# A convolution stage whose projection reads the tokens in phase order

## The chip, the cores and the metric

The kernel runs on the 8 cores of one Trainium2 chip. Each core handles one prompt stream of 2,048 tokens and two short streams of 32 tokens, 2,112 rows of 1,024 features, which lie in 17 tiles of 128 rows (the last has 64). The cores exchange nothing. The metric is the device time of the slowest core in microseconds. The stretches below are counted from the start of the span of core 4, the slowest in the profiled execution.

## What is computed

One layer of a streaming encoder: half an FFN, a mixing layer, attention over 256 memory tokens, a second half FFN, and a last norm. The change touches the mixing layer's first part, the convolution group:

```python
z = rms_norm(x, w['mix_norm']) @ w['w_in']
c_val, c_gate, hq, hf, hi, hg = jnp.split(z, SPLITS, axis=-1)   # 512 columns each
# conv group
u = c_val * jax.nn.sigmoid(c_gate)
u_ext = jnp.concatenate([buf, u], axis=1)                       # 30 rows of history ahead
y = depthwise_conv(u_ext, w_dw, width 31) + b_dw                # causal, per channel
y = jax.nn.silu(layer_norm(y, ln_g, ln_b))                      # over the 512 channels
```

`y` (called `ymc` in the kernel) later joins the output of the HGRN2 group, a gated recurrence with four heads, in one output projection. The last 30 rows of `u_ext` are an output too.

## The kernel before, in words

**Order of the work.** Every engine has its instruction list written out by hand, and semaphores alone tie the lists together. Nothing is planned at run time: a wait on one engine holds back all that stands behind it on that engine. The stages are FFN 1, convolution, HGRN2 (`h_slot(u)`, u from -7 to 16), attention, FFN 2. The recurrence needs its first projections some slots ahead, so `h_slot(-7)` to `h_slot(-2)` are woven into the tail of the convolution stage. This weave is called the seam.

**The convolution stage.** Tokens come in four blocks of 512 (b = 0 to 3), and a block of 64 for the short streams (b = 4). For each block:

- `norm_T` (TensorE, L697) transposes normed tiles (`xnb`, VectorE, L1544, `mix_scale`) eight times 128x128, and ScalarE copies the result to `xgC` (L1201, `mix_copy`). ScalarE's squares (L1196) and GpSimd's roots (L522, L525) feed `mix_scale`.
- `pairs(b)` projects: for each of four channel blocks `cc`, eight matmuls of 512 columns for the value (L812) and eight for the gate (L818); the weight is the stationary operand, the tokens stream. ScalarE takes the tanh of the gate (L1296). VectorE forms (tanh + 1) * value, twice the GLU result, in `glu` (L1657).
- The convolution works on four phases of the tokens (token 4n + f has phase f). `glu` reads the bank in token order and writes `ustg` by phase, neighbouring outputs 256 bytes apart. When the block's four products are there, SyncE issues 16 transfers (L406) that spread `ustg` over the partitions of `ubuf`, phases in the place of channels. There is one `ustg`: the products of block b wait for the transfers of block b-1.
- `halo(b)` (GpSimd, L602) copies the last 8 columns of the preceding `ubuf`.
- `conv_unit(b, j)` (TensorE, L845 and L849): 36 matmuls with tables in `toep`, two banks in turn. `conv_evict` (VectorE, L1678) adds the bias and puts the result into `acc`. After four of them come `ln_stats` (L1688, L1692), `ln_root` on GpSimd (L594, L596), and `ln_scale` (L1700), which writes `yh`.
- `y_T(b, q)` (TensorE, L794) transposes `yh` back, 8 times 128x128 for two channel blocks, into a bf16 view of bank 7 in phase order. `ymc_out` (ScalarE, L1320) applies gain, bias and Silu; it writes `ymc` in token order, so neighbouring outputs are 8 bytes apart. The one bank makes `y_T` wait for the preceding `ymc_out`.

**What sets the order around the change.** On TensorE, `norm_T(n)` waits for the copy of tile n-1. On ScalarE that copy stands behind the tanh of the next channel block, which waits for the next pair of TensorE:

```python
tanh_gate(b, 0)
sq(0)
tanh_gate(b, 1)
cp(0)
```

On GpSimd the roots of the LayerNorm stand behind `halo`, which waits for transfers. In the HGRN2 slots ScalarE takes Ln and Exp, then Silu and Tanh, with a table load at each switch; the Silu of slot u+1 waits for VectorE's `h_qkd`.

## Time and profile before

| | us |
|---|---|
| runs shown: median (lowest, highest) of 3 | 1694.27 (1691.13, 1713.08) |
| profiled execution, its own time | 1693.68 |
| its span on core 4 (all cores: 1681.5 to 1692.0) | 1692.0 |
| convolution stage with seam, 548.82 to 748.60 us | 199.8 |

TensorE is busy for 90% of the whole span (1530.8 us). The chain of waits runs through TensorE for 82% of it, so what matters in a stretch is where TensorE stands still and at which clock it works. In the line of tenths the FFN stages read 9 throughout; the convolution stage and the seam read 7 and 8. The stage begins with the first projection of block 0 and ends where slot -1 begins, with the transposes of line 936. Names: `ps_ta` to `ps_tg` are PSUM banks 1 to 7, `ps_tT` is bank 0, `sb_xres` is the residual stream, whose tiles are reused for weights. A group of eight matmuls reads 1.89 us in the timeline, though the next group begins 1.73 us after it: the last one's drain overlaps.

### The profile page before, as it was taken

What the parts mean: (1) busy time and instruction counts of PE and PEld (TensorE: products, weight loads), DVE (VectorE), ACT (ScalarE), POOL (GpSimd) and SP (SyncE); (2) the same over time, 40 slices, a digit from 0 to 9 for tenths busy, and PEclk for the clock granted to TensorE, in tenths of its full rate; (3) what the DMA queues carried; (4) which work ended last, traced back from release to release, by engine and by line L of the source; (5) the groups of instructions that cost most, each with busy time, mean ns of one, the idle gap of its engine ahead of it and who ended that gap; (6) DMA issues with size and microseconds to landing.
All of it is one profiled execution on the core that took longest, in us unless ns stands there. A gap on an engine that the chain in (4) does not pass through costs nothing.

```text
span 1692.0 us, 26691 instructions; the slowest of 8 cores (1681.5 to 1692.0 us)
## 1 busy us (share of the span) xinstructions
PE 1530.8 (90%) x9252; PEld 803.2 (47%) x9396; DVE 848.3 (50%) x1286; ACT 559.6 (33%) x1087; POOL 199.0 (12%) x312
## 2 busy tenths in 40 slices
PE   4899999999999678789998678888999999999996
PEld 2454544444545345644444345555455454444543
DVE  2454334444557556446665435566453434453447
ACT  4431111111122333487765536543531111111133
POOL 4210000000000210311111111010310000000012
PEclk9999999999999899899998789998999999999998
DMA  9925033543313852472222340041504020431014
GB/s 191 219 49 88 7 50 69 94 75 56 57 57 125 167 99 75 139 117 88 107 106 92 133 137 1 13 54 23 75 14 75 1 38 1 75 56 20 1 50 156
DMA packets 81394, 129.11 MB, mean 76 GB/s; under 512 B 15195, under 2 KB 52955, under 8 KB 80241
## 3 DMA queue, kind: packets, MB, share of 16 engines
q0 software_dynamic: 47248, 52.58, 21.5%
q1 hardware_dynamic: 34017, 74.83, 13.0%
q8 instruction: 79, 1.29, 0.3%
q14 instruction: 50, 0.41, 0.1%
HBM read 143.74 MB, written 34.00 MB: 105 GB/s over the span
## 4 chain that ended last, share of the span: by engine, by line
PE 82%; DVE 4%; issue 4%; ACT 4%; DMA 3%; SPq 1%; POOL 1%; DVEq 0%; POOLq 0%; ACTq 0%
PE ps_ta L737 9%; PE ps_tc L748 9%; PE ps_tb L737 9%; PE ps_td L748 9%; PE ps_tg L769 6%; PE ps_tf L769 6%; PE ps_te L769 6%; DMA sb_wu_f<-w1u 2%; PE ps_tT L697 2%; PE ps_tc L913 2%; PE ps_ta L913 1%; PE ps_ta L1121 1%; PE ps_tb L926 1%; PE ps_tc L1013 1%; PE ps_tc L926 1%
## 5 line engine op out<-in xcount | busy, mean ns | idle before, releaser
L1250 ACT ACTIVATE sb_sg_f<-ps_ta 128x512 f32<-128x512 f32 (+2 forms) x110 | 57.5, 523 | 403.1 <-PE ps_ta L737 401.8
L1582 DVE TENSOR_TENSOR sb_hT_f<-sb_sg_f,ps_tc 128x512 bf16<-128x512 f32 (+2 forms) x110 | 65.4, 594 | 237.9 <-PE ps_tc L748 226.5
L737 PE MATMUL ps_ta<-sb_xnT_f,sb_wg_f 128*128 128x512 bf16 (+2 forms) x866 | 176.9, 346 | 6.4 <-ACT sb_xnT_f L1201 4.1
L748 PE MATMUL ps_tc<-sb_xnT_f,sb_wu_f 128*128 128x512 bf16 (+2 forms) x875 | 175.7, 343 | 2.5 <-DMA sb_wu_f<-w1u 1.9
L1582 DVE TENSOR_TENSOR sb_hT_f<-sb_sg_f,ps_td 128x512 bf16<-128x512 f32 (+2 forms) x110 | 65.3, 594 | 219.2 <-PE ps_td L748 219.2
L748 PE MATMUL ps_td<-sb_xnT_f,sb_wu_f 128*128 128x512 bf16 (+2 forms) x869 | 174.3, 341 | 0.6
L737 PE MATMUL ps_tb<-sb_xnT_f,sb_wg_f 128*128 128x512 bf16 (+2 forms) x859 | 173.8, 341 | 1.1
L1250 ACT ACTIVATE sb_sg_f<-ps_tb 128x512 f32<-128x512 f32 (+2 forms) x110 | 57.4, 522 | 218.5 <-PE ps_tb L737 216.2
L769 PE MATMUL ps_tg<-sb_wd_f,sb_hT_f 128*128 128x512 bf16 (+1 forms) x485 | 127.1, 379 | 2.7 <-DVE sb_xres L1622 1.8
L769 PE MATMUL ps_tf<-sb_wd_f,sb_hT_f 128*128 128x512 bf16 (+1 forms) x490 | 128.0, 379 | 1.3 <-DVE sb_xres L1622 0.3
L769 PE MATMUL ps_te<-sb_wd_f,sb_hT_f 128*128 128x512 bf16 (+1 forms) x486 | 127.5, 379 | 1.8 <-DVE sb_xres L1622 1.0
L697 PE MATMUL ps_tT<-sb_idb,sb_xnb 128*128 128x128 bf16 (+1 forms) x560 | 46.7, 232 | 83.8 <-DVE sb_xnb L1544 47.6
L737 PEld LDWEIGHTS ps_ta<-sb_xnT_f,sb_wg_f 128*128 128x128 bf16 x880 | 83.0, 99 | 82.6 <-issue 12.4
L748 PEld LDWEIGHTS ps_tc<-sb_xnT_f,sb_wu_f 128*128 128x128 bf16 x880 | 84.0, 98 | 77.9 <-issue 5.6
L748 PEld LDWEIGHTS ps_td<-sb_xnT_f,sb_wu_f 128*128 128x128 bf16 x880 | 83.5, 98 | 72.3
L737 PEld LDWEIGHTS ps_tb<-sb_xnT_f,sb_wg_f 128*128 128x128 bf16 x880 | 83.3, 98 | 71.8
L1544 DVE SCALAR_TENSOR_TENSOR sb_xnb<-sb_xres,sb_rstd,sb_gb 128x1024 bf16<-128x1024 f32 (+1 forms) x68 | 88.3, 1302 | 41.3 <-POOL sb_rstd L525 28.9
L1622 DVE SCALAR_TENSOR_TENSOR sb_xres<-ps_tf,sb_xres 128x512 f32<-128x512 f32 (+1 forms) x136 | 93.7, 689 | 21.9 <-DVE sb_xres L1622 11.0
L1622 DVE SCALAR_TENSOR_TENSOR sb_xres<-ps_te,sb_xres 128x512 f32<-128x512 f32 (+1 forms) x136 | 93.7, 689 | 21.8 <-PE ps_te L769 10.8
L1622 DVE SCALAR_TENSOR_TENSOR sb_xres<-ps_tg,sb_xres 128x512 f32<-128x512 f32 (+1 forms) x136 | 93.6, 688 | 21.3 <-PE ps_tg L769 11.9
L1196 ACT ACTIVATE sb_sqj<-sb_xres 128x1024 bf16<-128x1024 f32 (+1 forms) x85 | 90.1, 1060 | 35.2 <-DVE sb_xres L1622 23.3
L522 POOL TENSOR_SCALAR sb_ss<-sb_ss 128x1 f32<-128x1 f32 (+1 forms) x85 | 40.3, 474 | 485.5 <-ACT sb_sqj L1196 484.0
(286 smaller groups left out, 2055.3 us busy)
## 6 DMA issues: line engine op xcount, KB each, us to landing
sb_xres<-x1d SPq DMA_DIRECT2D x16, 512.0 KB, 3.3
y_out<-sb_yb SPq DMA_DIRECT2D x16, 512.0 KB, 2.7
x2d<-sb_xres SPq DMA_DIRECT2D x14, 512.0 KB, 2.6
...
```

The costliest lines, as they stand in the source:

```text
L522: e.tensor_scalar(out=ss[0:rows, t:t + 1], in0=ss[0:rows, t:t + 1], scalar1=EPS, scalar2=None, op0=ALU.add).then_inc(s_ms, 1)
L697: mm = e.transpose(out=BF[:, k * 128:k * 128 + rows], in_=xnb[n % 2][0:rows, k * 128:(k + 1) * 128], identity=idb[0:rows, 0:rows])
L737: mm = e.matmul(pg[u % 2][:, 0:n], lhsT=wgs[s][:, k, fi * 128:(fi + 1) * 128], rhs=xnT[b][:, k, :], start=(k == 0), stop=(k == KC - 1))
L748: mm = e.matmul(pu[u % 2][:, 0:n], lhsT=wus[s][:, k, fi * 128:(fi + 1) * 128], rhs=xnT[b][:, k, :], start=(k == 0), stop=(k == KC - 1))
L769: mm = e.matmul(pd[d % 3][0:rows, :], lhsT=hT[i % 2][:, fi, ti * 128:ti * 128 + rows], rhs=wds[s][:, fi, dh * 512:(dh + 1) * 512], start=( ...
L913: mm = e.matmul(bank[0:rows, :], lhsT=lhs, rhs=win[part][:, k, :], start=(k == 0), stop=(k == KC - 1))
L926: mm = e.matmul(bank[:, 0:n], lhsT=win[part][:, k, h * 128:(h + 1) * 128], rhs=xg[:, k, 0:n], start=(k == 0), stop=(k == KC - 1))
L1196: e.activation(out=sqj[0:rows, :], in_=xres[0:rows, t, :], func=AF.Square, scale=1.0 / 32.0, accum_out=ss[0:rows, t:t + 1]).then_inc(s_sq, 1)
L1250: e.activation(out=sg[u % 2][:, 0:n], in_=pg[u % 2][:, 0:n], func=AF.Silu).then_inc(s_sg, 1)
L1544: e.scalar_tensor_tensor(out=xnb[n % 2][0:rows, :], in0=xres[0:rows, t, :], scalar=rstd[0:rows, t:t + 1], in1=gb[0:rows, :], op0=ALU.mult, ...
L1582: e.tensor_tensor(out=hT[i % 2][:, fi, 0:n], in0=sg[u % 2][:, 0:n], in1=pu[u % 2][:, 0:n], op=ALU.mult).then_inc(s_h, 1)
L1622: e.scalar_tensor_tensor(out=xres[0:rows, t, dh * 512:(dh + 1) * 512], in0=pd[d % 3][0:rows, :], scalar=0.5, in1=xres[0:rows, t, dh * 512: ...
```

## The change

- **Phase order at the source.** `pairs` streams the tokens with stride four (`"p (n f) -> p f n"`): the banks hold the block by phase, 4 x 128. `glu` then reads and writes contiguously. The small `uext` copy takes phase columns 120 to 127.
- **Three staging buffers.** Block 1 uses the residual's tile 7, block 3 tile 11, blocks 0 and 2 the old one. The wait of `glu` on the preceding block's transfers goes; block 2 waits for those of block 0. Since window weights live in tiles 6, 7 and 8 to 11, `win_load(3)` moves behind `halo(2)`, and GpSimd's folds of the gains into `wout` (0 to 3) are spread: folds 2 and 3 wait for all transfers of block 3.
- **LayerNorm transposes per channel block.** `y_T(b, cc)` is four matmuls with the identity as the streaming operand that write fp32 with stride four into bank 7, so the bank is in token order. `ymc_out` reads and writes 512 contiguous columns, one instruction per channel block. They stand between convolution units.
- **ScalarE's loop.** The copy of a tile comes directly behind the tanh of the same channel block.
- **VectorE's loop.** The scaling for the next block's first tile moves to the end of the block.
- **New seam.** The order of `pairs(4)`, the units of blocks 2 to 4, `y_T` and `h_slot` is new on TensorE, ScalarE and VectorE. On SyncE the load of `rstP` moves ahead of the short streams' 16 transfers, and the gains and `w_out` loads ahead of block 3's 16 transfers.

**ScalarE, the first two channel blocks of the stage** (tanh into `sb_tnc`, square from `sb_xres`, copy into `sb_xgC`), before:

```order
L1296 ACTIVATE sb_tnc<-ps_tc 128x512
L1196 ACTIVATE sb_sqj,sb_ss<-sb_xres 128x1024
L1296 ACTIVATE sb_tnc<-ps_td 128x512
L1201 COPY sb_xgC<-ps_tT 128x8x128
L1196 ACTIVATE sb_sqj,sb_ss<-sb_xres 128x1024
L1296 ACTIVATE sb_tnc<-ps_tc 128x512
L1201 COPY sb_xgC<-ps_tT 128x8x128
```

and now:

```order
L1328 ACTIVATE sb_tnc<-ps_tc 128x512
L1233 COPY sb_xgC<-ps_tT 128x8x128
L1228 ACTIVATE sb_sqj,sb_ss<-sb_xres 128x1024
L1328 ACTIVATE sb_tnc<-ps_td 128x512
L1233 COPY sb_xgC<-ps_tT 128x8x128
L1228 ACTIVATE sb_sqj,sb_ss<-sb_xres 128x1024
L1328 ACTIVATE sb_tnc<-ps_tc 128x512
```

The copy moved ahead of the square, and ahead of the next tanh.

**VectorE in the seam**, from the first recurrence operation on `sb_gc` on (`sb_acc` is `conv_evict`, `sb_bst` and `sb_bag` the statistics, `sb_yh` `ln_scale`, `sb_fgt` the forget gate), before:

```order
L1806 SCALAR_TENSOR_TENSOR sb_gc<-sb_rstP,sb_gc 128x512
L1798 TENSOR_SCALAR sb_fgt<-sb_fgt,sb_fc 128x512
L1678 TENSOR_TENSOR sb_acc<-ps_te,sb_cbB 128x4x4x32
L1678 TENSOR_TENSOR sb_acc<-ps_tf,sb_cbB 128x4x4x32
L1688 BN_STATS sb_bst<-sb_acc 128x6 x4
L1692 BN_AGGR sb_bag<-sb_bst 128x2 x4
L1816 TENSOR_TENSOR sb_xres<-sb_qs,sb_eg 128x512
L1821 SCALAR_TENSOR_TENSOR sb_xres<-sb_fgt,sb_gc 128x512
L1806 SCALAR_TENSOR_TENSOR sb_gc<-sb_rstP,sb_gc 128x512
L1798 TENSOR_SCALAR sb_fgt<-sb_fgt,sb_fc 128x512
L1700 TENSOR_SCALAR sb_yh<-sb_acc,sb_bag,sb_lrs 128x512 x4
L1678 TENSOR_TENSOR sb_acc<-ps_te,sb_cbB 16x4x4x32
L1678 TENSOR_TENSOR sb_acc<-ps_tf,sb_cbB 16x4x4x32
```

and now:

```order
L1844 SCALAR_TENSOR_TENSOR sb_gc<-sb_rstP,sb_gc 128x512
L1836 TENSOR_SCALAR sb_fgt<-sb_fgt,sb_fc 128x512
L1714 TENSOR_TENSOR sb_acc<-ps_tf,sb_cbB 128x4x4x32
L1724 BN_STATS sb_bst<-sb_acc 128x6 x4
L1728 BN_AGGR sb_bag<-sb_bst 128x2 x4
L1854 TENSOR_TENSOR sb_xres<-sb_qs,sb_eg 128x512
L1859 SCALAR_TENSOR_TENSOR sb_xres<-sb_fgt,sb_gc 128x512
L1844 SCALAR_TENSOR_TENSOR sb_gc<-sb_rstP,sb_gc 128x512
L1836 TENSOR_SCALAR sb_fgt<-sb_fgt,sb_fc 128x512
L1736 TENSOR_SCALAR sb_yh<-sb_acc,sb_bag,sb_lrs 128x512 x4
L1714 TENSOR_TENSOR sb_acc<-ps_te,sb_cbB 128x4x4x32
L1714 TENSOR_TENSOR sb_acc<-ps_tf,sb_cbB 128x4x4x32
L1714 TENSOR_TENSOR sb_acc<-ps_te,sb_cbB 128x4x4x32
```

In both the scaling `sb_yh` stands behind the slot's gate work. Before it belonged to block 3, now to block 2, and the evictions of block 3 follow it; the same pattern then repeats for block 3 and for block 4.

**GpSimd, blocks 1 and 2** (L590 is `win_load`, `sb_lrs` the LayerNorm roots, `sb_rstd` the norm's), before:

```order
L522 TENSOR_SCALAR sb_ss<-sb_ss 128x1
L525 TENSOR_TENSOR sb_rstd<-sb_ss,sb_mhalf 128x1
L602 COPY sb_ubuf<-sb_ubuf 128x16x8
L594 TENSOR_SCALAR sb_lrs<-sb_bag 128x4
L596 TENSOR_TENSOR sb_lrs<-sb_lrs,sb_mhalf 128x4
L619 DMA sb_xres<-w_out 128x4x1024
L522 TENSOR_SCALAR sb_ss<-sb_ss 64x1
```

and now:

```order
L522 TENSOR_SCALAR sb_ss<-sb_ss 128x1
L525 TENSOR_TENSOR sb_rstd<-sb_ss,sb_mhalf 128x1
L602 COPY sb_ubuf<-sb_ubuf 128x16x8
L590 DMA sb_xres<-w_in 128x8x512
L594 TENSOR_SCALAR sb_lrs<-sb_bag 128x4
L596 TENSOR_TENSOR sb_lrs<-sb_lrs,sb_mhalf 128x4
L619 DMA sb_xres<-w_out 128x4x1024
```

A weight load came between `halo(2)` and the first LayerNorm roots.

```diff
@@ -172,16 +172,18 @@
...
-        ustg = at(67072, "ustg", [128, 4, 4, 128], BF16)
+        ustg0 = at(67072, "ustg", [128, 4, 4, 128], BF16)
+        ustg = [ustg0] + [xres[:, t, :].bitcast(BF16).rearrange("p (c f n) -> p c f n", c=4, f=4) for t in (7, 11)]
+        USTG = [0, 1, 0, 2]
...
@@ -404,7 +405,7 @@
...
-                                    in_=ustg[cq * 32:(cq + 1) * 32, :, p, :]).then_inc(l_ub[b % 2], 16)
+                                    in_=ustg[USTG[b]][cq * 32:(cq + 1) * 32, :, p, :]).then_inc(l_ub[b % 2], 16)
                 if b < 3:
                     xg_store(b + 1)
@@ -414,20 +415,19 @@
...
                     w.wait_ge(s_cg, 12)
                     xg_load(0)
-            gain(NBATT, n_xattn)
-            w.wait_ge(t_x1[4], 32)
-            w.wait_ge(t_x1[3], 16)
-            for h in range(3):
-                e.dma_start(out=xr[h], in_=w_out[512 + h * 128:640 + h * 128, :]).then_inc(l_wog[h], 16)
-            w.wait_ge(s_cg, 16)
+                    gain(NBATT, n_xattn)
+                    w.wait_ge(t_x1[4], 32)
+                    w.wait_ge(t_x1[3], 16)
+                    for h in range(3):
+                        e.dma_start(out=xr[h], in_=w_out[512 + h * 128:640 + h * 128, :]).then_inc(l_wog[h], 16)
+            w.wait_ge(s_cg, 20)
+            e.dma_start(out=rstP[:], in_=rst64_d).then_inc(l_rst, 16)
@@ -610,9 +610,9 @@
             w.wait_ge(t_x1[1], 16)
             w.wait_ge(s_xn, NBMIX + 8)
             win_load(2, 1)
-            win_load(3, 1)
             rstds(NBMIX, 12, 16)
             halo(2)
+            win_load(3, 1)
...
@@ -620,11 +620,16 @@
             halo(3)
             ln_root(1, 128)
-            ln_root(2, 128)
             w.wait_ge(l_sm, 64)
-            for h in range(4):
+
+            def fold(h):
                 w.wait_ge(l_wog[h % 3], 16 * (h // 3 + 1))
+                if h >= 2:
+                    w.wait_ge(l_ub[1], 512)
                 e.tensor_scalar(out=wout[:, 4 + h, :], in0=xr[h % 3], scalar1=gn[:, h:h + 1], scalar2=None, op0=ALU.mult).then_inc(s_wog, 1)
+
+            fold(0)
...
@@ -643,14 +648,17 @@
...
+            fold(2)
+            ln_root(2, 128)
             egl_copy(0)
             ln_root(3, 128)
+            fold(3)
             egl_copy(1)
...
@@ -782,25 +790,35 @@
-            def y_T(b, q):
-                z = 2 * b + q
-                rows = 128 if b < 4 else 16
+            def y_T(b, cc):
                 w.wait_ge(s_yh, 4 * b + 4)
-                w.wait_ge(s_ymc, 2 * z)
+                w.wait_ge(s_ymc, 4 * b + cc)
                 w.wait_ge(s_hc, 2)
-                for cl in range(2):
-                    cc = 2 * q + cl
+                for p in range(4):
+                    mm = e.matmul(B7[:, :].rearrange("q (n f) -> q f n", f=4)[:, p, :], lhsT=yh[:, p, cc * 128:(cc + 1) * 128], rhs=idb[:],
+                                  start=True, stop=True)
+                mm.then_inc(s_yT, 1)
+
...
-            def pairs(b):
+            def pairs(b, ccs):
...
-                for cc in range(4):
+
+                def src(x, k, n):
+                    return x[:, k, :].rearrange("p (n f) -> p f n", f=4) if n == 512 else x[:, k, 0:n]
+
+                for cc in ccs:
                     i = 4 * b + cc
...
-                        mm = e.matmul((B1, B2)[i % 2][:, 0:n], lhsT=winc[0][:, k, cc * 128:(cc + 1) * 128], rhs=xg[:, k, 0:n],
+                        mm = e.matmul((B1, B2)[i % 2][:, 0:n], lhsT=winc[0][:, k, cc * 128:(cc + 1) * 128], rhs=src(xg, k, n),
...
-                    if b >= 2 and cc % 2 == 1:
-                        y_T(b - 2, cc // 2)
...
             def conv():
-                for b in range(4):
-                    pairs(b)
+                for b in range(3):
+                    pairs(b, range(4))
+                    if b >= 2:
+                        y_T(b - 2, 0)
                     if b >= 1:
                         for j in range(4):
                             conv_unit(b - 1, j)
+                            if b >= 2 and j < 3:
+                                y_T(b - 2, j + 1)
@@ -1157,24 +1177,36 @@
             ffn(0)
             conv()
-            pairs(4)
+            pairs(3, range(4))
+            y_T(1, 0)
+            pairs(4, (0, 1))
+            conv_unit(2, 0)
+            y_T(1, 1)
+            pairs(4, (2, 3))
+            y_T(1, 2)
             h_slot(-7)
-            conv_unit(3, 0)
-            conv_unit(3, 1)
+            y_T(1, 3)
+            conv_unit(2, 1)
+            conv_unit(2, 2)
             h_slot(-6)
-            conv_unit(3, 2)
-            conv_unit(3, 3)
+            conv_unit(2, 3)
             h_slot(-5)
             for j in range(4):
-                conv_unit(4, j)
+                conv_unit(3, j)
+                y_T(2, j)
             h_slot(-4)
+            conv_unit(4, 0)
             y_T(3, 0)
+            conv_unit(4, 1)
+            y_T(3, 1)
+            conv_unit(4, 2)
             conv_out(0)
-            y_T(3, 1)
+            y_T(3, 2)
+            conv_unit(4, 3)
+            y_T(3, 3)
...
@@ -1304,21 +1336,17 @@
...
-            def ymc_out(b, q):
-                z = 2 * b + q
+            def ymc_out(b, cc):
+                w.wait_ge(s_yT, 4 * b + cc + 1)
...
+                e.activation(out=ymc[:, cc, 512 * b:512 * b + 512], in_=B7[:, :], func=AF.Silu,
+                             bias=clb[:, cc:cc + 1], scale=clg[:, cc:cc + 1]).then_inc(s_ymc, 1)
...
-                tanh_gate(b, 0)
-                sq(0)
-                tanh_gate(b, 1)
-                cp(0)
-                sq(1)
-                tanh_gate(b, 2)
-                cp(1)
-                if b >= 2:
-                    ymc_out(b - 2, 0)
-                sq(2)
-                tanh_gate(b, 3)
-                cp(2)
-                sq(3)
-                cp(3)
-                if b >= 2:
-                    ymc_out(b - 2, 1)
+                for cc in range(4):
+                    tanh_gate(b, cc)
+                    cp(cc)
+                    sq(cc)
+                if b == 2:
+                    for cc in range(4):
+                        ymc_out(0, cc)
@@ -1649,14 +1678,21 @@
...
-                    if b >= 1:
-                        w.wait_ge(l_ub[(b - 1) % 2], 256 * ((b - 1) // 2 + 1))
+                    if b == 1:
+                        w.wait_ge(t_x1[1], 16)
+                        w.wait_ge(s_xn, NBMIX + 8)
+                    if b == 2:
+                        w.wait_ge(l_ub[0], 256)
-                    e.scalar_tensor_tensor(out=ustg[:, cc, :, :].rearrange("p f n -> p n f"),
-                                           in0=tn[:, :].rearrange("p (n f) -> p n f", f=4), scalar=1.0,
-                                           in1=bank[:, :].rearrange("p (n f) -> p n f", f=4), op0=ALU.add, op1=ALU.mult).then_inc(s_cu, 1)
+                    e.scalar_tensor_tensor(out=ustg[USTG[b]][:, cc, :, :].rearrange("p f n -> p (f n)"), in0=tn[:, :], scalar=1.0,
+                                           in1=bank[:, :], op0=ALU.add, op1=ALU.mult).then_inc(s_cu, 1)
...
             def conv_slot(b):
-                mix_scale(4 * b + 4)
+                if b == 0:
...
                 glu(b, 3)
-                if 1 <= b < 4:
+                mix_scale(4 * b + 8)
+                if 1 <= b < 3:
                     for j in range(4):
                         conv_evict(b - 1, j)
```

## Rows read from the trace of the kernel before

**Rows 1.** Spans and granted clock by core (span, mean granted TensorE clock).

```profile
core 4: 1692.0 us, clock 0.965
```

**Rows 2.** Waits of TensorE, 548 to 749 us (total, times, longest).

```profile
PE ps_tT L697 <- ACT sb_xgC L1201: 12.5, 7, 1.8
PE ps_tT L697 <- DVE sb_xnb L1544: 10.8, 2, 8.2
PE ps_tg L794 <- DVE sb_yh L1700: 10.6, 3, 6.9
PE ps_tg L794 <- ACT sb_ymc L1320: 8.3, 3, 5.1
PE ps_te L845 <- DVE sb_acc L1678: 2.9, 1, 2.9
```

**Rows 3.** Stretches: length, busy (instructions) per engine, PEclk, DMA share, GB/s.

```profile
548.00:749.00 201.00, 151.82 (x1370) 95.53 (x1383) 108.32 (x152) 84.44 (x114) 41.32 (x51) 0.89 0.56 121
587.00:595.00 8.00, 6.72 (x23) 2.94 (x24) 3.56 (x3) 0.33 (x1) 1.61 (x4) 0.60 1.04 124
622.00:631.00 9.00, 6.85 (x30) 3.27 (x32) 4.55 (x3) 1.98 (x3) 0.00 (x0) 0.69 0.49 91
655.00:661.00 6.00, 5.73 (x26) 2.95 (x28) 2.23 (x1) 0.10 (x1) 0.00 (x0) 0.72 0.33 124
680.00:691.00 11.00, 7.53 (x62) 5.10 (x64) 1.66 (x12) 6.11 (x7) 3.84 (x2) 0.59 0.88 282
712.00:718.00 6.00, 5.12 (x67) 5.15 (x68) 1.96 (x3) 1.27 (x3) 0.20 (x1) 0.72 0.01 3
728.00:736.00 8.00, 7.92 (x30) 3.62 (x32) 3.43 (x7) 6.99 (x9) 0.00 (x0) 0.66 1.08 154
```

**Rows 4.** Timeline of TensorE (start, us, name, count, [idle before <-releaser]).

```profile
548.82 1.90 PE L812 MATMUL ps_ta<-sb_xgC,sb_wincv 128*128 128x512 bf16 x8
550.56 1.89 PE L818 MATMUL ps_tc<-sb_xgC,sb_wincg 128*128 128x512 bf16 x7
552.28 0.61 PE L697 MATMUL ps_tT<-sb_idb,sb_xnb 128*128 128x128 bf16 x8
552.73 1.89 PE L812 MATMUL ps_tb<-sb_xgC,sb_wincv 128*128 128x512 bf16 x8
...
602.62 0.61 PE L845 MATMUL ps_te<-sb_toep,sb_ubuf 128*128 128x128 bf16 x8
...
610.44 1.67 PE L812 MATMUL ps_ta<-sb_xgC,sb_wincv 128*128 128x512 bf16 x7
...
748.60 0.38 PE L936 MATMUL ps_td<-sb_idb,sb_xres 128*128 128x128 bf16 x4 [0.93 <-ACT sb_cvo L1356]
```

**Rows 5.** Groups by line and shape, 548 to 749 us (busy, mean ns | idle before).

```profile
L1320 ACT ACTIVATE sb_ymc<-ps_tg,sb_clb,sb_clg 128x512 bf16<-128x512 bf16 x16 | 21.5, 1479 | 2.1 <-PE ps_tg L794 2.1
L1657 DVE SCALAR_TENSOR_TENSOR sb_ustg<-sb_tnc,ps_tb 128x512 bf16<-128x512 f32 x8 | 19.5, 2436 | 7.5 <-ACT sb_tnc L1296 7.5
...
L1544 DVE SCALAR_TENSOR_TENSOR sb_xnb<-sb_xres,sb_rstd,sb_gb 128x1024 bf16<-128x1024 f32 x12 | 16.7, 1390 | 0.3 <-DVE sb_xres L1622 0.3
...
L1688 DVE BATCH_NORM_STATS2 sb_bst<-sb_acc 128x6 f32<-128x512 f32 x16 | 9.9, 677 | 0.2
...
L1700 DVE TENSOR_SCALAR sb_yh<-sb_acc,sb_bag,sb_lrs 128x512 bf16<-128x512 f32 x16 | 7.7, 545 | 1.4 <-POOL sb_lrs L596 1.4
...
L1372 ACT ACT_TABLE_LOAD x5 | 6.4, 1283 | 4.4 <-DVE sb_fgt L1798 4.4
```

**Rows 6.** The page, part 5: FFN residual, same operation, contiguous output.

```profile
L1622 DVE SCALAR_TENSOR_TENSOR sb_xres<-ps_tf,sb_xres 128x512 f32<-128x512 f32 (+1 forms) x136 | 93.7, 689 | 21.9 <-DVE sb_xres L1622 11.0
```

**Rows 7.** Line 1296, the tanh of the gate (durations ns min/median/max).

```profile
L1296 ACT ACTIVATE sb_tnc<-ps_td x10: 224/597/598, 556.4 to 684.9; 128x512 f32<-128x512 f32 x8, 128x64 f32<-128x64 f32 x2
```

**Rows 8.** Timeline of VectorE: first product of block 1.

```profile
583.70 2.43 DVE L1657 SCALAR_TENSOR_TENSOR sb_ustg<-sb_tnc,ps_ta 128x512 bf16<-128x512 f32 x1 [10.82 <-DMA sb_ubuf<-sb_ustg]
```

**Rows 9.** Timeline of SyncE's queue: the sixteen transfers of block 0.

```profile
571.37 10.87 SPq L406 DMA_DIRECT2D sb_ubuf<-sb_ustg  x16
```

99 lines of the change are left out of this document (59 added, 40 removed).

## The prediction

> **What bounds the kernel now.** I read the spans first: core 4 is the slowest with 1692.0 us at a mean clock of 0.965 [rows 1], and TensorE is busy for 90% of it, so only its idle time and its slow clock can be won. In the stretch that the change touches, 548 to 749 us, it is busy for 151.8 of 201.0 us at a clock of 0.89 [rows 3]: 49.2 us idle. The waits name the owners [rows 2]: 12.5 us for ScalarE's copy of the transposed tile, seven times 1.8 us; 10.8 us for VectorE's scaled tile; 10.6 us for the LayerNorm's `yh`; 8.3 us for `ymc_out`; 2.9 us for an eviction. The largest single one, 8.2 us, has its cause on VectorE: its first product of block 1 waited 10.8 us for transfers [rows 8], and the tile stood behind it. SyncE issues those sixteen in 10.9 us [rows 9]; they were done 12.3 us after the issue began.
>
> The slow clock is in the same view. After each longer wait a stretch reads 0.59 to 0.72, a mixture of the full level (2.4 GHz) and the half one (1.2 GHz). The time lost is length times (1 - clock): 3.2, 2.8, 1.7, 1.7 and 2.7 us in the five that are nearly all busy, and 0.41 x 7.5 busy us = 3.1 us in 680 to 691 [rows 3]. Together 15.2 us.
>
> The stage runs from 548.8 to 748.6 us [rows 4], 199.8 us. Without idle time and slow clock 135.4 us of TensorE work are left. A count agrees: 48 groups of eight 512-column matmuls at 1.73 us (83.0), 13 tile transposes at 0.45 us (5.8), 20 convolution units at a quarter of 7.6 us (38.0; 602.62 to 610.44 with a pause of 0.2) [rows 4], and some 8 us in small groups. I use 135.
>
> **The change, part by part.** The matmuls are the same in number and columns, so 135 us stay unless a stride has a price.
>
> *Products.* `glu` took 2.44 us a piece [rows 5]. The same operation with contiguous output takes 0.69 us [rows 6]. I take 0.69: 16 x 1.75 = 28 us less on VectorE, which counts only where TensorE waits for it.
>
> *Projection loop.* Counted from the start of a pair: tanh at 3.7 us (two groups and the drain), 0.6 us long [rows 4, 7], copy of the tile 1.0 us behind it, product to 5.1 us, next scaling 1.39 us [rows 5] to 6.5 us. TensorE wants both at 7.4 us, when the second pair ends. So the seven waits of 1.8 us go. At block changes, the last copy comes 0.9 us late once (after block 0, if the history rows have landed).
>
> *Transfers.* Block 0's products end at 566 us, transfers at 578; the first unit needs them at 581.5. The reserve is 3 us. The 8.2 us go: nothing between the products of block 1 and 3 waits for a transfer, and GpSimd's roots for block 2 (behind `halo(1)`) are done by 581, needed at 582.6. But `halo(2)` waits for block 1's transfers (595.2), then issues a weight load (0.9 us), then computes the roots (1.4 us). `ln_scale(0)` starts at 598.1 instead of 595.5 and holds the next product and scaling: TensorE arrives at 600.4 and starts at 602.0, a new wait of 1.6 us.
>
> *Transposes back.* `y_T` is four matmuls, `ymc_out` 512 contiguous columns. Its price was 1.48 us [rows 5]; a contiguous one of this size took 0.60 [rows 7]. A unit of 1.9 us covers it. The 8.3 us go. On block 2's end TensorE stands at 614.7, after block 3's pairs at 628.9 us.
>
> *Seam.* Two short waits for the last products before the short streams' second half and before `h_slot(-7)`: 1.1 and 1.3 us. Then three long ones, all of one kind. Unit (2,3) ends at 648.7; eviction 0.9, statistics 4 x 0.68 + 0.3 [rows 5] to 652.5; then the slot's own work stands ahead of `ln_scale(2)`: the query's product lets ScalarE load its table (1.28 us [rows 5]) and take Silu and tanh, to 655.6; gate update 0.5; `ln_scale` four times 0.545 us at a distance of 0.47 to 658.1. TensorE, after slot -5 and unit (3,0), wants `yh` at 654.1: 4.0 us. The same for block 3: 670.2 against 674.1, 3.9 us. For the short streams: 688.2 against 691.6, 3.4 us. At the end the wait for `cvo` of 0.9 us [rows 4] stays. SyncE's moved loads land in time: `rstP` about 645, needed 643 by a scan that only holds VectorE; block 3's sixteen 643, the short ones' 656, needed 652 and 668. Fold 3 (3 us) ahead of `egl_copy(1)` ends at 673, needed at 684.
>
> Sum of new waits: 0.9 + 1.6 + 1.1 + 1.3 + 4.0 + 3.9 + 3.4 + 0.9 = 17.1 us. The three long ones will lower the clock as those before did. Waits of 1.8 us did it nowhere, and the prices were 1.7 to 3.2 us; I take 2.2 each, 6.6.
>
> *Strides on TensorE.* No row shows it reading or writing with a stride. The nearest rows are those of engines writing with one: 1479 against 597 ns on ScalarE at 8 bytes [rows 5, 7], 2436 against 689 ns on VectorE at 256 bytes [rows 5, 6]. For the write of `y_T`, 64 matmuls of 128 columns, some 55 ns each (eight in 0.45 us [rows 4]): between 0 and 64 x 55 x 1.48 = 5.2 us; I take 2. For the read in `pairs`, 256 matmuls at 216 ns: between 0 and 55.4 x 1.48 = 82 us. I take 0, because the slow rows are writes of 2 bytes into wider words and reads have nothing to merge; the upper end is a rival.
>
> ScalarE's write at 8 bytes costs 2.5 times the contiguous one [rows 5, 7]. The Trainium skill (SBUF — State Buffer, Door 1) says that accesses run at full bandwidth while each 16-byte line is hit at least twice, as a stride of 8 bytes does, and that any non-contiguous PSUM access slows matmuls significantly. By the first half the write would have been free, which this trace contradicts, if the stride is its cause, and the read in `pairs` is free; by the second `y_T` pays, which moves the sum toward 5 us.
>
> Sum: 135.0 + 17.1 + 6.6 + 2.0 = 160.7 us against 199.8: 39 us less. The stages after it wait for nothing in the seam that does not shift with it. Against the profiled execution's own 1693.68 us this gives 1654.6; the median of the runs shown is 0.6 us higher: **1655 us**.
>
> **The rivals.**
>
> *A longer seam.* I laid the chains with every handover at its best. Block 1's transfers begin while weight loads run; each microsecond they are late goes through `halo(2)` and the roots into TensorE's wait. If they and block 2's come 5 us late and the three chains of the seam are 2 us longer each, with one more fall of the clock: 5 + 3 + 6 + 3 = 17 us, **1672**. For: eight steps on four engines. Against: 10.9 us of issue set the transfers' pace even beside weight loads [rows 9].
>
> *The product does not get faster.* If the 2.44 us come from the PSUM read or the operand types and not from the write order, each scaling comes 1.75 us later: 4.4 us after a pair against 3.9 us that TensorE takes. 12 x 0.5 plus four products at block ends, 3 to 4 us: 10 us, **1665**. Against: the row with the same operand kinds reads 0.69 [rows 6].
>
> *The strided read is slow.* The price lies in every matmul of `pairs`, where TensorE is the bound. At twice the time, +55.4 us, of which the waits of 0.9, 1.6, 1.1 and 1.3 us cover 3: 1655 + 52 = **1707**, slower than before. At ScalarE's ratio, 1736. It decides from a factor of 1.7 on (39 / 55.4): 365 ns between matmul starts instead of 216. For: each row with a stride is slow. Against: those are writes.
>
> *Nothing falls.* The clock holds over waits of 4 us and the PSUM write is free: 1655 - 8.6 = 1646. It is the low side of my forecast.
>
> **How the numbers follow.** The forecast, 1646 to 1664, 0.64; the longer seam, 0.18; the unchanged product, 0.06; the slow read, 0.12. The range of 8 in 10 is 1645 to 1684: it leaves out the slow read and a little at the lower end. A measurement of this kernel tells about 2% (34 us) from no change; the forecast's 39 us lie close to it, and its high part (1660 to 1664) falls within. Faster by over 2%: 0.64 x 0.88 + 0.02 = 0.58. Slower by over 2%, half of the slow reads: 0.06. Within: 0.36.
>
> **What would show it.** Spacing of L830 and L836 at 216 ns: the read is free. The product at 0.69 us, `ymc_out` at 0.60. Seven waits for `xgC` and the 8.2 us gone, DMA absent among VectorE's waits. Waits of `y_T` for `yh`: three, 3 to 4 us, each followed by a stretch at a clock near 0.65. One of 1.6 us in block 2. Slot -1 begins near 710 us instead of 748.6. A spacing above 300 ns, a product above 2 us, or `yh` waits above 15 us in sum would make the prediction wrong.

## The result, and the profile after it

The changed kernel is slower: 1734.9 us, the median of four runs (1733.6 to 1831.6), against 1692.7 us for four of the kernel before. The ratio is 1.022 with an interval of 1.012 to 1.032: slower for certain, by more than 2% not for certain. I had forecast 1655 us, with a range of 1645 to 1684. The profiled execution took 1735.13 us with a span of 1733.5, that is 41.5 us more than before [rows 1].

Spans and mean granted clock by core, of the changed kernel:

```profile
core 0: 1710.2 us, clock 0.973
...
core 3: 1704.2 us, clock 0.976
core 4: 1733.5 us, clock 0.958
core 5: 1733.0 us, clock 0.958
core 6: 1705.1 us, clock 0.976
```

Six cores lie between 1704 and 1711 us, and two neighbours 23 us above them. So the loss has two parts, and the first is in the timeline of TensorE (start, duration, name, count), at the places of [rows 4], of core 4 as there:

```profile
545.89 3.77 PE L830 MATMUL ps_ta<-sb_xgC,sb_wincv 128*128 128x512 bf16 x8
549.49 3.79 PE L836 MATMUL ps_tc<-sb_xgC,sb_wincg 128*128 128x512 bf16 x8
553.10 0.63 PE L705 MATMUL ps_tT<-sb_idb,sb_xnb 128*128 128x128 bf16 x8
553.56 3.77 PE L830 MATMUL ps_tb<-sb_xgC,sb_wincv 128*128 128x512 bf16 x8
557.16 3.79 PE L836 MATMUL ps_td<-sb_xgC,sb_wincg 128*128 128x512 bf16 x8
...
768.36 0.42 PE L956 MATMUL ps_td<-sb_idb,sb_xres 128*128 128x128 bf16 x4 [0.88 <-ACT sb_cvo L1375]
```

Eight matmuls of `pairs` take 3.60 us (553.56 to 557.16), where they took 1.73. There are 32 such groups: 59.8 us more. Slot -1 begins at 768.4 us instead of 748.6. The stage itself began at 545.9 us instead of 548.8 on this core (the cores come to it some us apart in every execution), so it takes 222.5 us instead of 199.8. The stretch of 549 to 769 us (length, busy time by engine, granted clock, DMA share, GB/s):

```profile
549.00:769.00 220.00, 202.74 (x1369) 100.26 (x1374) 80.51 (x148) 75.37 (x115) 35.35 (x46) 0.96 0.48 97
```

TensorE is idle for 17.3 us instead of 49.2 [rows 3], VectorE is busy for 80.5 instead of 108.3, and the clock rose from 0.89 to 0.96. What the change was to relieve is relieved here. The waits (total, times, longest), against [rows 2]:

```profile
PE ps_tg L798 <- DVE sb_yh L1736: 9.3, 2, 4.7
PE ps_tg L807 <- DVE sb_yh L1736: 3.5, 1, 3.5
PE ps_ta L946 <- ACT sb_ymc L1342: 1.2, 1, 1.2
PE ps_tb L830 <- DVE sb_xres L1694: 1.0, 1, 1.0
```

The seven waits for the copy, the one of 8.2 us and those of `y_T` for `ymc_out` are gone. The groups by line and shape (busy, mean ns | idle before), against [rows 5]:

```profile
L1342 ACT ACTIVATE sb_ymc<-ps_tg,sb_clb,sb_clg 128x512 bf16<-128x512 f32 x16 | 12.4, 776 | 25.9 <-PE ps_tg L798 25.9
...
L1694 DVE SCALAR_TENSOR_TENSOR sb_ustg<-sb_tnc,ps_ta 128x512 bf16<-128x512 f32 x4 | 2.8, 689 | 21.6 <-ACT sb_tnc L1328 21.6
```

The product takes 0.69 us as forecast, `ymc_out` 0.78 where I took 0.60.

The second part lies behind the stage. The stretch 785 to 905 us, in the HGRN2 slots, on core 0 and then on core 4:

```profile
785.00:905.00 120.00, 118.28 (x730) 57.33 (x728) 80.48 (x147) 84.14 (x183) 13.11 (x27) 1.00 0.29 103
...
785.00:905.00 120.00, 118.60 (x599) 53.59 (x610) 67.68 (x121) 71.79 (x155) 11.47 (x23) 0.81 0.24 80
```

TensorE is busy throughout on both, but core 4 is granted 0.81, a value between the two levels of 1.2 and 2.4 GHz, and works through 599 of its instructions where core 0 does 730. Core 4's clock had fallen over the last waits of the seam (0.88 mean over 706 to 769), as core 0's had (0.86). Core 0 came back to 1.00; cores 4 and 5 stayed at 0.81 until about 925 us. From slot -1 to the end core 0 takes 942 us (1710.2 - 768.2) and core 4 takes 965 (1733.5 - 768.4), where core 4 took 943 in the kernel before (1692.0 - 748.6). So of the 41.5 us some 22 come from this clock, and 20 from slot -1 beginning later. Three of the four runs of the changed kernel have such a pair of neighbours: cores 4 and 5, then 2 to 5, then 4 and 5. In the fourth (1831.6 us), as in some runs of most kernels below, a whole die took longer at a lower clock; no reading rests on such runs, and "undisturbed" below means a run with neither such a die nor such a pair.

### The profile page after: what moved, and what is told of

Its sections match the earlier page's. It is cut to its first block, busy times and chain, and to the rows that moved or that the text cites. A ratio compares the mean times of both kernels' runs of the same rounds, so it can differ in the third digit from the quotient of the medians.

```text
span 1733.5 us, 26715 instructions; the slowest of 8 cores (1704.2 to 1733.5 us)
## 1 busy us (share of the span) xinstructions
PE 1607.7 (93%) x9260; PEld 814.2 (47%) x9396; DVE 824.4 (48%) x1286; ACT 552.4 (32%) x1087; POOL 194.7 (11%) x312
## 4 chain that ended last, share of the span: by engine, by line
PE 87%; DVE 3%; issue 3%; ACT 3%; DMA 3%; POOL 1%; DVEq 0%; POOLq 0%; ACTq 0%; SPq 0%
PE ps_ta L745 9%; PE ps_tb L745 8%; PE ps_tc L756 8%; PE ps_td L756 8%; PE ps_tg L777 6%; PE ps_tf L777 6%; PE ps_te L777 6%; PE ps_ta L933 2%; DMA sb_wu_f<-w1u 2%; PE ps_tT L705 2%; PE ps_tc L933 2%; PE ps_tb L830 2%; PE ps_td L836 2%; PE ps_ta L830 2%; PE ps_tc L836 2%
```

## The experiments

Theory A: the strided read halves TensorE's rate in `pairs`, and the rest of the forecast stands. Rivals: the strided PSUM write, the new order or the buffers cost the time; and for the clock of 0.81, that it comes from the strided read (K1), from what runs just before the seam (K2), or from how the cores arrive at the slots (K3; K4 is its later form, that the two cores of a pair arrive in step).

### The plain read (e1)

```diff
-                    return x[:, k, :].rearrange("p (n f) -> p f n", f=4) if n == 512 else x[:, k, 0:n]
+                    return x[:, k, 0:n]
```

> The changed kernel with one edit: pairs reads the tokens one after the other again, not every fourth. The edit leaves the phase order out (the later stages then get their tokens in another order), nothing else is left out; the number and size of all instructions stay. In the changed kernel a channel block's 16 matmuls of 512 columns take about 7.6 us in place of 3.9, and slot -1 of the HGRN2 stage begins at 768.2 to 768.4 us. Theory A (the read at a distance of 8 bytes halves TensorE's rate): 16 blocks x 3.7 us = 59 us go, of which waits that were covered take some back; slot -1 begins at 710 (705 to 725), time about 1655 (1645 to 1670). Rival B (the strided output of y_T or the new order of the blocks costs the time): slot -1 stays within 5 us of 768 and the time above 1700. Rival D, on the granted clock of 0.81 that cores 4 and 5 alone showed from 765 to 925 us: if it comes from the stage before it, it is gone here; if it comes from what the HGRN2 slots themselves do right after this seam, it is there again and costs the slowest cores another 23 us (1678).

Measured: 1660.0, 1660.7 and 1657.1 us undisturbed, ratio 0.982 (0.979 to 0.984). Eight matmuls are back at 1.73 us, and core 4 begins slot -1 at 710.5 (two lines of core 2, then the first of the stage and the first of slot -1 on core 4):

```profile
549.91 1.89 PE L830 MATMUL ps_tb<-sb_xgC,sb_wincv 128*128 128x512 bf16 x8
551.64 1.89 PE L836 MATMUL ps_td<-sb_xgC,sb_wincg 128*128 128x512 bf16 x8
```

```profile
544.33 1.90 PE L830 MATMUL ps_ta<-sb_xgC,sb_wincv 128*128 128x512 bf16 x8
...
710.53 0.38 PE L956 MATMUL ps_td<-sb_idb,sb_xres 128*128 128x128 bf16 x4 [0.93 <-ACT sb_cvo L1375]
```

The stage takes 166.2 us on that core instead of 222.5, so the read costs 56.3 us of it; the other 3.5 of the 59.8 us cover waits. On the mean of the eight cores it takes 167.7 instead of 222.5. Without the strided read the change gains 31 us. This kernel hands the later stages their tokens in another order, which leaves the instructions as they are.

### The price by distance (e2, e3, e14, e7, e8)

The same line with `f=2` and with `f=8`, and with `(n f g) -> p f n g`, `f=2, g=2`, two tokens side by side and then a step.

> The changed kernel, pairs reading every second token (4 bytes apart) in place of every fourth (8 bytes apart); two phases in place of four, so what the stage computes is left out in its right order, all instructions stay. Theory A1 (the rate falls in step with the distance): half of the excess is left or none, 512 columns in 216 to 300 ns. Theory A2 (anything not side by side costs the full factor): matmuls as far apart as with every fourth, about 0.48 us, slot -1 near 768.

> The changed kernel, pairs reading every eighth token (16 bytes apart); what is left out is again the right order alone. Theory A1 (the rate falls in step with the distance in bytes): the matmuls stand twice as far apart as with every fourth, 0.9 us, and slot -1 begins some 115 us later, near 885. Theory A2 (one price for any stride): as with every fourth, 0.48 us, slot -1 near 768.

> The changed kernel, pairs reading two tokens side by side (4 bytes) and then going 8 bytes on from where the two began, two passes (the order of the tokens is wrong, the instructions are those of the changed kernel). Theory N (the read delivers a fixed number of bytes passed over per time, 9.1 bytes per ns: 512 columns spread over 2 passes of 1024 bytes, as with every second token): 0.225 us for 512 columns, eight in 1.80. Rival O (every step to a new place of 8 bytes or more costs the same 0.88 ns, a step within 4 bytes costs nothing extra): half of the columns step, 0.225 to 0.33 us. Rival P (an access pattern with an inner part of two is slow whatever the distance): 0.45 us or more, as in the changed kernel.

Every second token, then two side by side, then every eighth (timelines of TensorE):

```profile
551.35 1.97 PE L836 MATMUL ps_td<-sb_xgC,sb_wincg 128*128 128x512 bf16 x8
553.15 0.61 PE L705 MATMUL ps_tT<-sb_idb,sb_xnb 128*128 128x128 bf16 x8
```

```profile
550.89 1.97 PE L836 MATMUL ps_td<-sb_xgC,sb_wincg 128*128 128x512 bf16 x8
552.70 0.61 PE L705 MATMUL ps_tT<-sb_idb,sb_xnb 128*128 128x128 bf16 x8
```

```profile
544.96 7.36 PE L830 MATMUL ps_ta<-sb_xgC,sb_wincv 128*128 128x512 bf16 x8
552.13 7.38 PE L836 MATMUL ps_tc<-sb_xgC,sb_wincg 128*128 128x512 bf16 x8
559.33 1.03 PE L705 MATMUL ps_tT<-sb_idb,sb_xnb 128*128 128x128 bf16 x8
```

And the stretch 560 to 640 us of that kernel, core 7:

```profile
560.00:640.00 80.00, 79.63 (x135) 15.64 (x133) 11.76 (x15) 15.33 (x23) 5.18 (x12) 0.50 0.31 54
```

| Read in `pairs` | 512 columns | Bytes stepped over per column | Time of the kernel |
|---|---|---|---|
| side by side | 0.216 us | 2 | 1657 to 1661 |
| every second | 0.225 | 4 | 1659.1 |
| two side by side, then a step | 0.226 | 4 on the mean | 1682 (with the clock of 0.81) |
| every fourth (the change) | 0.450 | 8 | 1733.6 to 1735.1 (with the clock of 0.81) |
| every eighth | 0.900 | 16 | 1835.5 |

The time of 512 columns is the larger of 0.216 us and the bytes stepped over divided by 9.1 per ns (2048, 4096 and 8192 bytes). So the first expectation holds with a threshold: up to 4 bytes a column nothing or little is paid, beyond it the time goes with the distance. Two side by side and a step (e14) fits the same rule, theory N; rival P is out. Rival O, one price for every step of 8 bytes or more, meets e14 at its lower end, 0.225, but not the last two rows, where the price of a step doubles with its length. The last row adds that the rate doesn't hang on TensorE's clock: the group at 544.96 took 7.17 us with a granted clock of 0.93 (545 to 552 us), the next 7.20 at 0.50, the lower level of 1.2 GHz (552 to 560). What exactly delivers at that rate the trace doesn't show. No run goes beyond 16 bytes, so whether the price grows on there or levels off is open.

The same price per channel block shows in halves, with `if b < 2` and with `if b in (2, 3)` in place of `if n == 512`:

> The changed kernel with the read of every fourth token in blocks 0 and 1 alone; blocks 2 and 3 are read one after the other (the right order of the tokens is left out there). Theory A (3.6 us in place of 1.73 for eight matmuls, in each of 16 channel blocks): half of the 75 to 77 us of fast runs that lie between the plain read (1657) and the changed kernel (1734), less the half of the 23 us that the clock of 0.81 makes: slot -1 begins near 739 (730 to 745); time 1684 without the clock of 0.81, 1707 with it. On that clock: rival K1 (it comes wherever the stage before had long unbroken strided reads): seen here and with blocks 2 and 3 strided; rival K2 (only what runs just before the seam matters): not here; rival K3 (it hangs on when the eight cores come to the HGRN2 slots, not on the read): may be seen here or not, in no step with the blocks.

> The changed kernel with the read of every fourth token in blocks 2 and 3 alone; blocks 0 and 1 are read one after the other (the right order of the tokens is left out there). Theory A: as with blocks 0 and 1 strided, slot -1 near 739 (730 to 745), since each strided channel block costs the same; time 1684 without the clock of 0.81, 1707 with it. On that clock: K1 expects it here too; K2 (what runs just before the seam) expects it here and not with blocks 0 and 1; K3 expects no step with the blocks.

Slot -1 began at 739.5 to 741.6 and at 733.7 to 740.0 us. The undisturbed run of the first took 1687.3 us, of the second 1683.9. Each half costs 25 to 28 us against the 1659 of the plain read. Pairs of neighbours some 22 us longer than the rest came in at least eight of ten runs of the first and ten of twelve of the second, so K2 is out.

### What the product, the order and the buffers are each worth (e5, e6, e9)

First the product of the changed order at the old length, then the faster product alone in the kernel before:

> The changed kernel with a plain read on TensorE and the product of the kernel before (reads side by side, writes bf16 every fourth, 2.44 us); nothing left out. It keeps the three staging buffers, the transposes per channel block and the new seam. Theory A (the seven waits of 1.8 us for the copies came from the 2.44-us product on VectorE): they come back, 12.5 us against the plain read with the 0.69-us product (1657), so 1670 (1662 to 1680). Rival F (the new order alone takes the product off the path, since the rows' scales are asked for one channel block earlier): 1657 to 1661, as with the product of 1.07 us.

```diff
-                    e.scalar_tensor_tensor(out=ustg[:, cc, :, :].rearrange("p f n -> p n f"),
-                                           in0=tn[:, :].rearrange("p (n f) -> p n f", f=4), scalar=1.0,
-                                           in1=bank[:, :].rearrange("p (n f) -> p n f", f=4), op0=ALU.add, op1=ALU.mult).then_inc(s_cu, 1)
+                    e.scalar_tensor_tensor(out=ustg[:, cc, :, :],
+                                           in0=tn[:, :].rearrange("p (n f) -> p f n", f=4), scalar=1.0,
+                                           in1=bank[:, :].rearrange("p (n f) -> p f n", f=4), op0=ALU.add, op1=ALU.mult).then_inc(s_cu, 1)
```

> The kernel before with one edit, nothing left out: the product goes through its elements phase by phase, so that it writes side by side and reads every fourth fp32 (1.07 us, measured in the kernel with the product's strided reads) in place of 2.44 us. Order, buffers, transposes and seam as before. Theory A (the product's length is worth the seven waits): 1.8 x 7 = 12.5 us go, 1690 to 1678 (1672 to 1684); the 8.2-us wait for the staging transfers stays. Rival F (the order and the buffers bring the gain, the product alone nothing): 1686 to 1691.

The first was not quite what its text says: its product wrote neighbouring outputs 256 bytes apart, as before, but read every fourth too, so its products land in another order. Its length is the old one all the same, 2.44 us; its only undisturbed run took 1669.3 us, the plain read with the 0.69-us product 1657 to 1661. Theory A holds in size, about 10 us, and fails in place. The first two rows of the waits of its core 0, and then those of core 4 in the kernel before with the faster product alone:

```profile
PE ps_tg L798 <- DVE sb_yh L1735: 9.3, 2, 4.7
PE ps_tT L705 <- DVE sb_xnb L1573: 8.3, 6, 4.3
```

```profile
PE ps_tT L697 <- ACT sb_xgC L1201: 14.3, 8, 1.8
PE ps_tg L794 <- DVE sb_yh L1700: 8.9, 3, 6.9
PE ps_tg L794 <- ACT sb_ymc L1320: 8.4, 3, 5.1
PE ps_tT L697 <- DVE sb_xnb L1544: 4.0, 1, 4.0
```

With the slow product in the new order the waits for the copy `sb_xgC` did not come back; with the fast product in the old order they all stayed. They go with the order, not with the product. They name ScalarE's copy, which the new order puts ahead of the square and of the next tanh; no run changed that place alone. The faster product alone took its undisturbed runs to 1679.2 to 1685.6 us, 9 us less than before (median 1681.9 against 1690.8; over all compared runs, pairs included, the ratio is 0.994, 0.988 to 0.999): `sb_xnb` fell from 10.8 to 4.0 us and `sb_yh` from 10.6 to 8.9 [rows 2]. That lies in theory A's range of 1672 to 1684 by luck, as the waits that were to go stayed and others shrank.

Then the one staging buffer, put back into a version with plain read:

```diff
-        USTG = [0, 1, 0, 2]
+        USTG = [0, 0, 0, 0]
...
+                    if b >= 1:
+                        w.wait_ge(l_ub[(b - 1) % 2], 256 * ((b - 1) // 2 + 1))
```

> The version with the 1.07-us product, with one part of the change undone, nothing left out: all blocks stage their products in one buffer again, and the product of a block waits until the transfers of the block before have landed, as before the change. Theory A (the wait of 8.2 us for the staging buffer was on TensorE's path and three buffers removed it): it comes back once or twice, 8 to 11 us, so 1661 to 1670 (1667 to 1675). Rival G (the transfers are hidden in the new order, since the blocks' convolution units now follow each block's product more loosely): 1661 to 1664. On the clock of 0.81: cores that wait for transfers come to the HGRN2 slots further apart; if a pair of neighbours gets 0.81 only when both come within about 1 us of each other (theory K4, drawn from the seven pairs that showed it, 0.15 to 1.1 us apart, and the pairs that did not, 0.8 to 7.3 us apart), few runs here show it.

VectorE's product of block 1 waits for the transfers again, and TensorE for the tile behind it (core 0, timeline of VectorE, then waits of TensorE):

```profile
576.87 1.05 DVE L1686 SCALAR_TENSOR_TENSOR sb_ustg<-sb_tnc,ps_ta 128x512 bf16<-128x512 f32 x1 [11.10 <-DMA sb_ubuf<-sb_ustg]
```

```profile
PE ps_tT L705 <- DVE sb_xnb L1573: 11.2, 3, 7.8
```

The undisturbed cores of the profiled run took 1663 and 1666 us, against 1651 to 1660 for the same version with three buffers: 9 to 10 us on the mean, as expected; no run of this kernel was undisturbed. At least nine of the eleven had such a pair of neighbours, where I had expected few.

### The phase order elsewhere (e4, e13, e11)

On VectorE's read (the version that the later ones build on), then in TensorE's write into PSUM:

```diff
...
+                    e.scalar_tensor_tensor(out=ustg[USTG[b]][:, cc, :, :],
+                                           in0=tn[:, :].rearrange("p (n f) -> p f n", f=4), scalar=1.0,
+                                           in1=bank[:, :].rearrange("p (n f) -> p f n", f=4), op0=ALU.add, op1=ALU.mult).then_inc(s_cu, 1)
```

> The changed kernel with the phase order moved from TensorE's read to the product on VectorE, and nothing left out: pairs reads the tokens one after the other; the product writes its bf16 result side by side (phase by phase) and reads its two fp32 operands, one of them in PSUM, every fourth (16 bytes apart). Before, the product read side by side and wrote every fourth: 2.44 us; in the changed kernel all is side by side: 0.69 us. Theory A (only strided bf16 writes cost VectorE, strided fp32 reads don't): the product takes 0.7 to 0.8 us and the time is that of the plain read, about 1655. Rival E (a strided read costs VectorE as a strided write does): the product takes 1.5 to 2.5 us; TensorE then waits for the products, 16 x (2.4 + 0.6 - 3.9) is negative, so up to 10 us, 1655 to 1670.

> The version with the plain read on TensorE and the product that writes side by side and reads every fourth (1.07 us) once more, in five rounds, for an interval. Expected from its two undisturbed runs (1661.3, 1661.6) against 1690 of the kernel before: a ratio of 0.983 (0.980 to 0.986).

```profile
L1692 DVE SCALAR_TENSOR_TENSOR sb_xres<-sb_tnc,ps_ta 128x512 bf16<-128x512 f32 x4 | 4.3, 1072 | 4.8 <-ACT sb_tnc L1328 4.8
```

The product takes 1.07 us, between the two expectations, and the whole 1660.6 to 1661.6 us in its four undisturbed runs. (Where the expectation says that the old product wrote every fourth, its outputs lay 256 bytes apart.) In four of the ten runs a pair of cores had the clock of 0.81; with two of these among the four compared, the ratio of the six later runs is 0.989 (0.983 to 0.995), not the 0.983 expected.

> The version with the units ahead, with the phase order made on the way out: pairs reads the tokens one after the other and writes each column of its result 512 bytes on in PSUM, phase after phase; the product is that of the changed kernel, all side by side (0.69 us). Nothing left out. Theory L (a scattered write into PSUM costs TensorE what y_T's does, 0.41 us for 512 columns in place of 0.216): the eight matmuls of a half take 3.3 us, 16 x 3.1 = 50 us more, of which waits take some back: 1695 to 1706, and with the clock of 0.81 22 more. Rival M (only y_T pays, for its weight loads; the write order is free): eight matmuls in 1.73 us, product 0.69 us, 1653 to 1656.

```profile
554.08 3.60 PE L833 MATMUL ps_tb<-sb_xgC,sb_wincv 128*128 128x512 bf16 x8
557.47 3.64 PE L839 MATMUL ps_td<-sb_xgC,sb_wincg 128*128 128x512 bf16 x8
560.90 0.65 PE L705 MATMUL ps_tT<-sb_idb,sb_xnb 128*128 128x128 bf16 x8
```

3.4 us for eight: a scattered PSUM write costs TensorE nearly as much as the strided read (3.6). 1701.8 to 1703.3 us. Theory L holds.

> The version with the plain read and the 1.07-us product; y_T writes its four fp32 parts of 128 columns side by side into PSUM, not every fourth element (so each conv output channel's tokens are in the wrong order; nothing else is left out). With the strided write four such matmuls at full clock stand 0.41 us apart as a group, where 4 x 128 columns at the plain rate (512 in 0.216) would be 0.22. Theory J (the write costs TensorE twice the time): 16 groups x 0.19 = 3.0 us, of which what stands at a wait is covered: 1661 to 1658.5 (1657 to 1660) in undisturbed runs. Rival (the group is paced by its weight loads, 0.13 us each, and not by the write): the groups stay at 0.41 us and the time at 1661.

```profile
666.12 0.39 PE L798 MATMUL ps_tg<-sb_idb,sb_yh 128*128 128x128 bf16 x4
666.34 0.61 PE L861 MATMUL ps_tf<-sb_toep,sb_ubuf 128*128 128x128 bf16 x8
```

0.22 us for the four, where the strided write took 0.40. The one undisturbed run took 1657.1 us, 3.5 less. I take 3 us for the write of `y_T`, with one run behind it.

### Units ahead of the waits (e12)

```diff
-            for j in range(4):
-                conv_unit(3, j)
-                y_T(2, j)
+            conv_unit(3, 0)
+            conv_unit(3, 1)
+            y_T(2, 0)
+            conv_unit(3, 2)
+            y_T(2, 1)
...
```

> The version with the plain read and the 1.07-us product, with one more change of order on TensorE: at the two places where the transposes of yh wait 4.6 and 4.7 us for VectorE's scaling (y_T of blocks 2 and 3), a second convolution unit, and at the second place the transpose for the sample's output, goes ahead of them; nothing left out. Theory H (the waits shrink by the work put ahead): a unit of block 3 is 36 matmuls, about 2.0 to 2.6 us, and one of block 4 with the transpose 2.4 us; together 4 to 5 us less, 1661 to 1657 (1653 to 1660), a little more if the clock dips near them shrink. Rival I (what moves is given back, because conv_unit(3,2) or the last y_T then waits for the eviction or for ScalarE): 1660 to 1663.

> The version with the plain read, the 1.07-us product and the convolution units ahead of the waits once more, for more runs of its state: 1655.5 (1654 to 1658) undisturbed, ratio 0.980 (0.978 to 0.982). On the clock of 0.81: in four runs so far no pair of neighbouring cores showed it, where the same without the units ahead showed it in six of ten. Theory K4 (a pair shows it when both its cores begin slot -1 within 0.7 us of each other, rarely beyond 1.3 us): the pairs of the profiled run that are further apart are at 1.00; some runs of those to come will have it, 1677 to 1680.

The two waits shrank from 4.6 and 4.7 to 2.7 and 1.4 us; 2.0 us came back at the last `y_T` of each row (core 0 of e12_again):

```profile
664.38 0.60 PE L798 MATMUL ps_tg<-sb_idb,sb_yh 128*128 128x128 bf16 x4 [2.73 <-DVE sb_yh L1740]
...
672.55 0.60 PE L798 MATMUL ps_tg<-sb_idb,sb_yh 128*128 128x128 bf16 x4 [1.02 <-ACT sb_ymc L1347]
...
682.47 0.60 PE L798 MATMUL ps_tg<-sb_idb,sb_yh 128*128 128x128 bf16 x4 [1.43 <-DVE sb_yh L1740]
```

Eight of ten runs were undisturbed, 1655.3 to 1657.7 us, on the median 1655.8 against 1661.0 without. The ratio is 0.980 (0.978 to 0.981) for the first four runs and 0.982 (0.978 to 0.987) for the six later ones, where one compared run had the clock of 0.81. This version computes the whole reference and beats both kernels.

### The clock of 0.81 (e10)

> The version with the plain read and the 1.07-us product, and in every channel block of blocks 0 to 3 the eight matmuls of the value half done twice (the second time from the start, so the result is the same): 16 x 1.73 = 27.7 us more for TensorE, without any stride. Time without the clock of 0.81: 1661 + 26 = 1687 (1683 to 1690), as with the strided read in two blocks; slot -1 near 740. On that clock: theory K4 (a stage that TensorE alone paces brings neighbouring cores into step, and a pair in step gets 0.81 in the HGRN2 slots that follow): 0.81 on at least one pair in most runs, 22 us on the slowest core, 1708, and in the profile the pairs that show it began slot -1 within about 1 us of each other, the others further apart. Rival K1 (the strided read is what brings it): in no run.

Its undisturbed run took 1681.1 us, 2 us below the range expected, the others mostly 1703 to 1705: at least eight of ten runs had 0.81 on some pair, with no strided read on TensorE anywhere. K1 is out, as e5 (at least nine of eleven runs) says too. Nor does the clock come with the change alone: of 31 runs of the kernel before that ran beside e5 to e8, three have a pair some 20 us longer than the rest (1709.6 to 1712.6 us). The distance between the moments at which the two cores of a pair (0 and 1, 2 and 3, and so on) begin slot -1, over the 18 profiled executions of this study, 72 pairs, and how many of them had 0.81 in the 80 us after:

| Distance of the two starts | Pairs | at 0.81 |
|---|---|---|
| below 0.7 us | 9 | 9 |
| 0.7 to 1.25 us | 16 | 6 |
| above 1.25 us | 47 | 2 |

The two above are 1.37 and 2.05 us. In the kernel before the four distances were 3.4 to 5.7 us, in the changed one 0.58 on the pair with 0.81 and 1.2 to 5.3 on the others. This goes with K4: neighbours that enter the dense slots in step are held at 0.81 together. But it is a count after the fact. I did not set the distance myself, since all cores run one program, and e9, whose transfers were to pull the cores apart, did not do so. That being in step is the cause is not shown; that the strided read isn't needed is.

Two of the 72 pairs had 0.81 in an earlier stage instead, so the slots aren't needed either: cores 0 and 1 of e6 in FFN 1 (0.81 over 60 to 160 us), and cores 2 and 3 of e9 in the convolution stage. The stretch 600 to 650 us of e9, core 2 and then core 4:

```profile
600.00:650.00 50.00, 48.37 (x389) 29.88 (x391) 26.96 (x51) 14.12 (x23) 9.64 (x12) 0.81 0.75 165
...
600.00:650.00 50.00, 43.67 (x427) 28.17 (x430) 25.88 (x51) 15.92 (x27) 12.06 (x12) 1.00 0.81 170
```

Just before, cores 2 and 3 had begun the same group of block 1 at 585.85 and 585.86 us; in the other three pairs the two cores began it 1.3 to 2.2 us apart. This goes with K4 once more, in another stage.

The Trainium skill (TensorE: Matmul & The Clock Gate, Part 1) describes a peak-current limiter at 13/16 of the clock for a whole die once three of its cores run dense matmuls. 13/16 is 0.8125, and the level of 0.81 agrees; here pairs of neighbours had it while the other two cores of their die ran dense at 1.00.

## Why the prediction was wrong

*The strided read taken as 0*: the step that failed. I had bounded it by 0 and 82 us and took the lower end with the argument that "the slow rows are writes of 2 bytes into wider words and reads have nothing to merge". No row bore that out. The read at 8 bytes costs a factor of 2.08, 56.3 us of the stage on core 4. The rival *The strided read is slow* foresaw it at twice the time, +52 us and 1707; six cores ended at 1704 to 1711. It had a chance of 0.12, too little for a term that had a row with 2.5 times the price at the very same 8 bytes [rows 5, 7]. (That ratio set two different activations side by side; the same Silu, now reading fp32 and writing side by side, took 0.78 us, which makes it 1.9.) The Trainium skill's rule (SBUF — State Buffer, Door 1), full bandwidth while each 16-byte line is hit at least twice, would have the read at 8 bytes free, as the forecast took it; the measurement decides, 0.450 us against 0.216. By its other half PSUM writes with a stride pay, and they do: 3.4 us for eight, 0.40 for `y_T`.

*The second loss was on no list.* The clock of 0.81 on two cores is some 22 of the 41.5 us. Neither forecast nor rivals had it. In the profiled execution of before no stretch of the slots shows it.

*Products*: 0.69 us as forecast. *Projection loop*: the seven waits went, as forecast, with the new order. *Transfers*: the 8.2 us went, and e9 brings 9 us back; the new wait in block 2 was 3.3 us on core 4 of the plain read and 4.0 on core 2, not 1.6. On core 2 `ln_scale(0)` began at 597.6, as forecast (598.1), but TensorE came at 597.9, earlier than my 600.4. *Seam*: 4.6, 4.7 and 3.5 us for 4.0, 3.9 and 3.4; the short ones 1.2 and 1.0 for 1.3 and 1.1. *`ymc_out`*: 0.78 us for 0.60, covered in both. *Write of `y_T`*: about 3 us for 2. *Slow clock*: over 548 to 709 us core 4 of the plain read has 0.95, 8 us lost, for 6.6. *The unchanged product*, a rival: 10 us forecast, about 10 measured.

Without the strided read the stage ended on core 4 at 710.5 us (710 forecast) and the kernel took 1657 to 1661 us (1655 forecast). The first agreement is luck: the stage took 166.2 us, not 160.7, and had begun 4.5 us earlier than in the trace of before. Against the kernel before, run beside it, the gain is 31 us where 39 were forecast. Nearly all of the 5.5 us are the waits (20.0 us in sum on core 4, for 17.1), the clock and the write of `y_T`.

Two sums were off without deciding anything. Of the five stretches called nearly all busy two were busy for 6.72 of 8 and 6.85 of 9 us [rows 3]; by busy time the slow clock took 13.6 us, not 15.2, and 137 us of work are left instead of 135.4. And the slow read at ScalarE's ratio gives 1734, with the same 3 us covered, not 1736.
